# Sums of squares of the query heads: squares as the moving side, a selector of eight columns as weights

### What is the reference?

```python
def rms_norm(x, g):
    xf = x.astype(jnp.float32)
    y = xf * lax.rsqrt(jnp.mean(xf * xf, axis=-1, keepdims=True) + EPS)
    return (y * g.astype(jnp.float32)).astype(x.dtype)
...
        "qa": rope(rms_norm(qa.reshape(b, t, H_A, HEAD_DIM), q_norm_a), pos),
        "qb": rope(rms_norm(qb.reshape(b, t, H_B, HEAD_DIM), q_norm_b), pos),
```

### What was edited?

The squares of a query unit are split into a rounded high part (a new copy on ScalarE) and the rest (a new subtraction, on VectorE for MoBA units, on GpSimd for DSA units). TensorE multiplies both parts with a selector of 8 columns as weights, 288 columns moving, into one bank of 8 partitions a kind: two matmuls a unit in place of six, one slot after a MoBA unit and two slots after a DSA unit. After the last unit of a kind VectorE copies the 8x288 sums out (adding epsilon) in slot 13 or 18, TensorE transposes them in three pieces in the same slot, VectorE copies these in slot 14 or 19 and GpSimd takes the power there (13 and 17 before). The use of the scales stays where it was.

```diff
-POWER_SLOT, EXPAND_SLOT = {13: MOBA, 17: DSA}, {17: MOBA, 21: DSA}
+SUMS_SLOT, POWER_SLOT, EXPAND_SLOT = {13: MOBA, 18: DSA}, {14: MOBA, 19: DSA}, {17: MOBA, 21: DSA}
+SUM_DELAY = {MOBA: 1, DSA: 2}
...
# GpSimd, in slot u, behind the rotation of unit u - 2 and ahead of the power
+                if u - 1 in QUERY_UNITS[4:8]:
+                    i = index_among(u - 1, SCALED)
+                    pool.wait_ge(zsq_hi, index_among(u - 1, QUERY_UNITS) + 1)
+                    nc.gpsimd.tensor_tensor(sqlo[:, i % 2, :], act_tmp[:, i % 2, 0, :], sqhi[:, i % 2, :].bitcast(F32),
+                                            ALU.subtract).then_inc(zsq_lo, 1)
...
# ScalarE, behind the square
-                    if i >= 2:
-                        act.wait_ge(zms_done, i - 1)
+                    if u in QUERY_UNITS:
+                        j = index_among(u, QUERY_UNITS)
+                        if j >= 2:
+                            act.wait_ge(zsq_lo, j - 1)
+                            act.wait_ge(qsum_done, j - 1)
+                        else:
+                            act.wait_ge(zms_done, j + 1)
                     nc.scalar.activation(act_tmp[:, i % 2, 0, :], z, ACT.Square).then_inc(zsq_ready, 1)
                     act.wait_ge(zsq_ready, i + 1)
+                    if u in QUERY_UNITS:
+                        nc.scalar.activation(sqhi[:, i % 2, :], act_tmp[:, i % 2, 0, :], ACT.Copy).then_inc(zsq_hi, 1)
...
# VectorE, in slot u, behind the slot's search and softmax steps and ahead of the eviction of unit u
+                if u in SUMS_SLOT:
+                    kind = SUMS_SLOT[u]
+                    dve.wait_ge(qsum_done, 4 * kind)
+                    nc.vector.tensor_scalar(qsum[:], ps[Q_BANK[kind]][0:HEADS, 0:N], EPS, None, ALU.add).then_inc(qsum_ready, 1)
                 if u in POWER_SLOT:
                     kind = POWER_SLOT[u]
-                    dve.wait_ge(zms_done, len(NORMED) + 4 * kind)
+                    dve.wait_ge(qsum_T, kind)
                     for r, c0, c1 in ((P, 0, 2 * HEADS), (NS_TOK, 2 * HEADS, 3 * HEADS)):
-                        ins = nc.vector.tensor_scalar(qms[0:r, kind - 1, c0:c1], ps[Q_BANK[kind]][0:r, c0:c1], EPS, None, ALU.add)
+                        ins = nc.vector.tensor_copy(qms[0:r, kind - 1, c0:c1], ps[Q_BANK[kind]][0:r, C_TURNED + c0:C_TURNED + c1])
                     ins.then_inc(qms_ready, 1)
+                if u - 1 in QUERY_UNITS[0:4]:
+                    i = index_among(u - 1, SCALED)
+                    dve.wait_ge(zsq_hi, index_among(u - 1, QUERY_UNITS) + 1)
+                    nc.vector.tensor_tensor(sqlo[:, i % 2, :], act_tmp[:, i % 2, 0, :], sqhi[:, i % 2, :].bitcast(F32),
+                                            ALU.subtract).then_inc(zsq_lo, 1)
...
# TensorE, in slot u, behind unit u
-                if u - 1 in SCALED[len(NORMED):]:
...
-                    for t in (0, 2, 1):
-                        r = P if t < 2 else NS_TOK
-                        ins = nc.tensor.matmul(bank[0:r, t * HEADS:(t + 1) * HEADS], act_tmp[:, i % 2, 0, t * P:t * P + r],
-                                               c_(C_QSEL + (4 * k + j) * HEADS, HEADS), start=j == 0 and t == 0, stop=j == 3 and t == 1)
-                    ins.then_inc(zms_done, 1)
+                for kind in (MOBA, DSA):
+                    if u - SUM_DELAY[kind] in QUERY_UNITS[4 * kind - 4:4 * kind]:
+                        n = index_among(u - SUM_DELAY[kind], QUERY_UNITS)
...
+                        pe.wait_ge(zsq_lo, n + 1)
+                        select = qsel[:, n * HEADS:(n + 1) * HEADS]
+                        nc.tensor.matmul(sums, select, sqhi[:, i % 2, :], start=n % 4 == 0, stop=False)
+                        nc.tensor.matmul(sums, select, sqlo[:, i % 2, :], start=False, stop=n % 4 == 3).then_inc(qsum_done, 1)
+                if u in SUMS_SLOT:
+                    kind = SUMS_SLOT[u]
+                    pe.wait_ge(qsum_ready, kind)
+                    for t in range(3):
                         r = P if t < 2 else NS_TOK
+                        ins = nc.tensor.transpose(ps[Q_BANK[kind]][0:r, C_TURNED + t * HEADS:C_TURNED + (t + 1) * HEADS],
+                                                  qsum[:, t * P:t * P + r], cst[0:HEADS, C_ID:C_ID + HEADS])
+                    ins.then_inc(qsum_T, 1)
```

More of the change, by code:

```diff
@@ L203 @@
 N_ROOTS = 2
-POWER_SLOT, EXPAND_SLOT = {13: MOBA, 17: DSA}, {17: MOBA, 21: DSA}
+SUMS_SLOT, POWER_SLOT, EXPAND_SLOT = {13: MOBA, 18: DSA}, {14: MOBA, 19: DSA}, {17: MOBA, 21: DSA}
+SUM_DELAY = {MOBA: 1, DSA: 2}
+C_TURNED, C_EXPANDED = 320, 352
 HALF_HD = HD // 2
@@ L272, in build @@
         roots, _ = sb("roots", [P, N_ROOTS, N], at=blk(16))
+        sqhi, _ = sb("sqhi", [P, 2, N], F32R, at=blk(41))
+        sqlo, _ = sb("sqlo", [P, 2, N], F32R, at=blk(18))
         masksb, _ = sb("masksb", [NS_TOK, NK_S], BF16, at=blk(43))
@@ L306, in build @@
         rinv = new("rinv", [P, 4 * N_STEPS])
+        qsel = new("qsel", [P, 2 * 4 * HEADS], F32R)
+        qsum = new("qsum", [HEADS, N])
         qms = new("qms", [P, 2, 3 * HEADS])
@@ L358, in build @@
             "qms_ready rq_ready rq_ps rcol_ready minus_half".split()]
+        qsel_ready, zsq_hi, zsq_lo, qsum_done, qsum_ready, qsum_T = [sem(s) for s in
+            "qsel_ready zsq_hi zsq_lo qsum_done qsum_ready qsum_T".split()]
         keys_apart, keys_twice = sem("keys_apart"), sem("keys_twice")
@@ L410, in sample_columns @@
             return ap.rearrange(order, b=N_SEQ, m=4, s=2, t=N_NEW)[:, s]
+        QUERY_UNITS = list(range(U_QB, U_QA + 4))
         def z_bank(u):
@@ L976, in _ @@
             nc.vector.tensor_copy(expb[:], c_(C_EXP, 2 * P, NS_TOK)).then_inc(masks_ready, 1)
+            nc.vector.tensor_copy(qsel[:], c_(C_QSEL, 2 * 4 * HEADS)).then_inc(qsel_ready, 1)
             vp = first["P"]
@@ L1082, in _ @@
                     hs = c_(C_HSEL, HEADS).unsqueeze(1).to_broadcast([P, 2, HEADS])
-                    expanded = ps[Q_BANK[kind]][:, 4 * HEADS:6 * HEADS].rearrange("p (g h) -> p g h", g=2)
+                    expanded = ps[Q_BANK[kind]][:, C_EXPANDED:C_EXPANDED + 2 * HEADS].rearrange("p (g h) -> p g h", g=2)
                     link(nc.vector.tensor_tensor(rsel[:], expanded, hs, ALU.mult))
@@ L1429, in _ @@
                     unit(vp + u, ps[z_bank(u)], normed)
-                if u - 1 in SCALED[len(NORMED):]:
[L1431 to L1436, removed]
-                    for t in (0, 2, 1):
+                for kind in (MOBA, DSA):
+                    if u - SUM_DELAY[kind] in QUERY_UNITS[4 * kind - 4:4 * kind]:
+                        n = index_among(u - SUM_DELAY[kind], QUERY_UNITS)
+                        i = index_among(u - SUM_DELAY[kind], SCALED)
+                        sums = ps[Q_BANK[kind]][0:HEADS, 0:N]
+                        if n == 0:
+                            pe.wait_ge(zroot_ready, len(NORMED))
+                            pe.wait_ge(qsel_ready, 1)
+                        pe.wait_ge(zsq_lo, n + 1)
[6 more added lines that the diff above has]
+                    for t in range(3):
                         r = P if t < 2 else NS_TOK
-                        ins = nc.tensor.matmul(bank[0:r, t * HEADS:(t + 1) * HEADS], act_tmp[:, i % 2, 0, t * P:t * P + r],
-                                               c_(C_QSEL + (4 * k + j) * HEADS, HEADS), start=j == 0 and t == 0, stop=j == 3 and t == 1)
-                    ins.then_inc(zms_done, 1)
+                        ins = nc.tensor.transpose(ps[Q_BANK[kind]][0:r, C_TURNED + t * HEADS:C_TURNED + (t + 1) * HEADS],
+                                                  qsum[:, t * P:t * P + r], cst[0:HEADS, C_ID:C_ID + HEADS])
+                    ins.then_inc(qsum_T, 1)
                 if u in EXPAND_SLOT:
@@ L1445, in _ @@
                     for g in range(2):
-                        ins = nc.tensor.matmul(ps[Q_BANK[k + 1]][:, (4 + g) * HEADS:(5 + g) * HEADS],
+                        ins = nc.tensor.matmul(ps[Q_BANK[k + 1]][:, C_EXPANDED + g * HEADS:C_EXPANDED + (g + 1) * HEADS],
                                                c_(C_EXP + g * P, P, NS_TOK), rq[0:NS_TOK, k, 2 * HEADS:3 * HEADS],
```

### What does the profiler show before the change?

How to read it: one execution, slowest core, us unless ns; L and a number is a source line. 1 busy time by engine, 2 the same in 40 slices (tenths; PEclk the granted TensorE clock), 3 DMA queues, 4 the chain that set the end, 5 groups by cost and what they waited for, 6 DMA issues and landing times.

```text
span 631.6 us, 13052 instructions
## 1 busy us (share of the span) xinstructions
PE 624.0 (99%) x4804; PEld 606.7 (96%) x4804; DVE 417.1 (66%) x751; ACT 296.2 (47%) x480; POOL 137.1 (22%) x194
## 2 busy tenths in 40 slices
PE   8999999999999998999999999999999999999998
PEld 6899999999999998988889899999999999999998
DVE  5865656566555468799999849877656566574441
ACT  7644434344433345554744657554435353443330
POOL 1577775000011217663200000360000000000000
PEclk9999999999999999999999999999999999999999
DMA  8767676545545536634232325535454545546430
GB/s 321 273 224 240 209 227 209 180 144 166 190 147 173 193 127 195 219 128 139 81 134 85 117 68 173 185 112 195 138 171 162 168 164 167 158 158 204 164 107 20
DMA packets 34908, 104.79 MB, mean 166 GB/s; under 512 B 6065, under 2 KB 8753, under 8 KB 34865
## 3 DMA queue, kind: packets, MB, share of 16 engines
q1 hardware_dynamic: 30960, 98.50, 46.9%
q0 software_dynamic: 3616, 4.73, 2.6%
q10 hardware_dynamic: 288, 0.99, 0.4%
HBM read 100.21 MB, written 1.70 MB: 161 GB/s over the span
## 4 chain that ended last, share of the span: by engine, by line
PE 93%; DVE 2%; DMA 2%; ACT 1%; SPq 1%; POOL 0%; issue 0%; ACTq 0%
PE ps L1207 29%; PE ps L1209 28%; PE ps L1208 28%; PE ps L1333 2%; DMA x<-in_x 1%; PE ps L1405 1%; PE ps L1364 1%; PE ps L1439 1%; PE ps L1395 1%; DMA tmp<-qi 1%; DVE wlo L856 1%; PE ps L1323 1%; SPq L489 1%; ACT whi L624 0%; PE ps L1216 0%
## 5 line engine op out<-in xcount | busy, mean ns | idle before, releaser
L856 DVE TENSOR_TENSOR wlo<-raw,whi 128x1024 fp32r<-128x1024 f32 (+2 forms) x180 | 217.9, 1215 | 115.5 <-ACT whi L624 115.3
L1207 PE MATMUL ps<-nhi,whi 128*128 128x288 f32 (+1 forms) x944 | 282.9, 300 | 0.4 <-DVE kv L1110 0.4
L1208 PE MATMUL ps<-nlo,whi 128*128 128x288 f32 (+1 forms) x944 | 278.5, 295 | 0.0
L1209 PE MATMUL ps<-nhi,wlo 128*128 128x288 f32 (+1 forms) x944 | 277.6, 294 | 0.0
L624 ACT ACTIVATE whi<-raw 128x1024 fp32r<-128x1024 f32 (+2 forms) x180 | 181.1, 1029 | 122.8 <-PE ps L1209 115.5
L1207 PEld LDWEIGHTS ps<-nhi,whi 128*128 128x128 f32 (+1 forms) x944 | 176.6, 187 | 4.6 <-issue 2.7
L1209 PEld LDWEIGHTS ps<-nhi,wlo 128*128 128x128 f32 (+1 forms) x944 | 177.3, 188 | 0.0
L1208 PEld LDWEIGHTS ps<-nlo,whi 128*128 128x128 f32 (+1 forms) x944 | 176.9, 187 | 0.3
L1207 PE MATMUL ps<-hhi,whi 128*128 128x288 f32 x336 | 99.5, 296 | 0.0
L1208 PE MATMUL ps<-hlo,whi 128*128 128x288 f32 x336 | 99.1, 295 | 0.0
L1209 PE MATMUL ps<-hhi,wlo 128*128 128x288 f32 x336 | 98.8, 294 | 0.0
(11 more groups left out here) (188 smaller groups left out, 673.1 us busy)
## 6 DMA issues: line engine op xcount, KB each, us to landing
raw<-in_weights SPq DMA_DIRECT2D x164, 512.0 KB, 3.5
raw<-in_weights SPq DMA_DIRECT2D x16, 384.0 KB, 3.6
raw<-in_weights SPq DMA_DIRECT2D x4, 256.0 KB, 5.2
kt<-in_cache_kidx_a POOLq DMA_DIRECT2D x32, 32.0 KB, 3.0
kt<-in_cache_k_b POOLq DMA_DIRECT2D x16, 64.0 KB, 3.4
kt<-in_cache_k_a POOLq DMA_DIRECT2D x32, 32.0 KB, 3.1
vb_pg<-in_cache_v_b POOLq DMA_DIRECT2D x16, 64.0 KB, 3.2
cst<-in_constants ACTq DMA_DIRECT2D x1, 948.0 KB, 7.7
```

Source lines behind the costliest of these rows:

```text
L856: nc.vector.tensor_tensor(wlo[:, v % NU, 0:nk, 0:w], raw[:, v % NR, 0:nk, 0:w], whi[:, v % NU, 0:nk, 0:w].bitcast(F32), ALU.subtract).then ...
L1207: nc.tensor.matmul(out[0:w, 0:N], h, hi, start=start and i == 0, stop=False)
L1208: nc.tensor.matmul(out[0:w, 0:N], h, lo, start=False, stop=False)
L1209: ins = nc.tensor.matmul(out[0:w, 0:N], l, hi, start=False, stop=stop and done is not False and i == len(ks) - 1)
```

### How fast was the old version?

| what | before |
|---|---|
| median of 3 runs | 633.75 us |
| profiled execution | 633.28 us, span 631.6 us |
| TensorE busy | 624.0 us (99%), 93% of the chain that ended last |
| VectorE busy | 417.1 us (66%) |
| ScalarE busy | 296.2 us (47%) |
| GpSimd busy | 137.1 us (22%) |
| 271 to 279 us: TensorE, VectorE busy | 8.00, 7.60 of 8 us |
| 287 to 295 us: TensorE, VectorE busy | 8.00, 7.72 of 8 us |
| 295 to 303 us: TensorE, VectorE busy | 8.00, 7.69 of 8 us |
| 303 to 311 us: TensorE, VectorE busy | 8.00, 7.79 of 8 us |
| granted TensorE clock | 1.00 throughout |

### What was expected?

TensorE was taken to bound the kernel, VectorE nearly as full. TensorE was to leave slot 18 4.7 + 1.6 + 0.2 = 6.5 us later, the 2.0 us saving already swallowed by waits: 640.0 us, 636.0 to 643.0.

### Did it help?

New time over old: 1.0228, so slower.

The changed kernel takes 649.14 us (median of 6 runs, 646.77 to 649.54) against 634.0 us (6 runs, 633.67 to 634.67): 1.0228 times as long, 95% interval 1.0212 to 1.0244, or 15.1 us more. Two of the six executions took 646.8 and 646.9 us, the other four 649.1 to 649.5; the profile is of one of the four. In the profiled execution (649.07 us, span 647.4 us) all of it has come about by the end of slot 18: what follows there on TensorE began at 298.91 us before and begins at 314.92 us now, 16.0 us later, and the rest of the span is 332.5 us long where it was 332.7 us.

The account below looks back on a forecast made before the run.

Parts of the forecast that it names:

- Slower, because TensorE stops for other engines: Whole kernel: TensorE waits inside its own queue; slower by over 0.2%, chance 0.88, at 640.0 us.
- The saving: TensorE's matmuls: 4.8 us become 2.2 us, less six transpositions of 0.1 us; about 2.0 us gained if nothing waits.
- The power on GpSimd comes too late for VectorE: GpSimd's power, a slot later: ends near 288 us, VectorE wanted the scales at 286.64 us; about 1.4 us late.
- TensorE loses the lead of 4.7 us that it had on VectorE: Slot 18: TensorE must wait for VectorE's copy of the DSA sums; lead from 298.91 to 303.59 us lost.
- VectorE reaches slot 18's copy about 1.6 us later: Slot 18: late power and late logits delay VectorE's copy of the DSA sums by about 1.6 us.
- the last one on GpSimd: Last DSA subtraction, behind a rotation at 294.47 us: TensorE wants it after unit 17, stops, hands VectorE logits late.

Follow-up runs that it names:

- the reordered kernel: Changed kernel, all instructions kept, reordered on GpSimd, VectorE and TensorE, MoBA transpositions still in slot 13: 637.77 us, 1.006 times the kernel before.
- the run with all the other moves: Changed kernel with VectorE's and TensorE's reordering, MoBA transpositions in slot 13, GpSimd's subtractions and power left behind the rotation: 645.07 us, 1.0172 times the kernel before.

### Why the prediction named the right side and missed the size

The main cause: the change makes TensorE wait inside its own queue for new results of VectorE and GpSimd, 11.1 us in six places that had no wait before (3.5 us the longest), with some 13 us of its work at the lower clock behind three of them. With all the instructions of the change kept and only their order altered so that TensorE finds those results ready, the kernel took 634.66 us in place of 649.14, against 634.16 before. How the loss divides between the waits and the clock behind them was not separated cleanly.

- **Slower, because TensorE stops for other engines: right.** The forecast was 640.0 us, 636.0 to 643.0; measured were 649.14 us. The saving was put at 2.0 us: six matmuls of 0.60 us together give way in each unit to two of about 0.14 us each, and six transpositions are added. It is there: in the altered order, with the clock at 1.00, TensorE is busy for 622.1 us against 624.0 before. As forecast, waits took that gain away.
- **The power on GpSimd comes too late for VectorE: right, and larger.** Forecast was an end near 288 us, about 1.4 us late where the scales are first used. It ended at 293.5 us, and VectorE, by then some 4.5 us late itself, stood 2.38 us for it.
- **TensorE loses the lead of 4.7 us that it had on VectorE: right, but mostly not in slot 18.** It came to that slot's transpositions at 313.1 us in place of 298.91, 14.2 us late already, waited 1.5 us there, and went on at 314.92 us, just behind VectorE's copy. With GpSimd's subtraction and power moved ahead of its rotation, and nothing else, it waited 6.2 us in that place.
- **"VectorE reaches slot 18's copy about 1.6 us later": the step that failed.** It came 10.9 us later than the place had been reached before (314.48 in place of 303.59 us at the eviction behind the copy). The forecast added the lost lead, VectorE's delay and 0.2 us for the transpositions: 4.7 + 1.6 + 0.2 = 6.5 us. With 10.9 us for the delay the same sum gives 15.8 us, and TensorE was 16.0 us late: the sum was right in form and this term was too small. The prediction took VectorE's old times as given, shifted only by the late power and late logits. But VectorE needs TensorE's units and logits, so stops of TensorE, the early ones too, come back: VectorE was 4.3 us late already at unit 10 (261.87 in place of 257.60 us), for which it waited 3.79 us in place of 2.02, and it waited 3.04 us for logits in slot 18, where it had not waited before.
- **Missing from the sum: the MoBA subtractions on VectorE.** Of the subtractions only the last one on GpSimd was named as a stop of TensorE. That stop came, 3.5 us; an earlier one for GpSimd, 1.8 us in slot 15, was not named. For VectorE TensorE waited 2.6 us in slot 9 and 1.4 us in slot 12. In slot 9 VectorE evicted unit 8 only at 253.06 us, behind a reciprocal of 1.94 us, and began the subtraction at 255.08 us, behind a split of weights of 1.73 us; TensorE had ended unit 9 at 253.7 us. In slot 12 the subtraction stood behind 2.9 us of weighted sums.
- **Missing from the sum: the clock.** The prediction has no term for it. It fell to the lower level behind waits of 2.6, 1.8 and 3.5 us, for about 13.2 us of work, and half of that, 6.6 us, is lost. The busy time bears this out: 628.6 us in the change, 622.1 us with the same instructions in the altered order at a clock of 1.00, 6.5 us less. Added to 11.1 us of waits and 0.7 us by which unit 9 already ended later (253.7 against 253.0 us), less the 2.0 us saved, this is 16.4 us; TensorE was 16.0 us late at the end of slot 18. This counts where TensorE's time went, not what would come back. Taken away by itself the lower clock is worth less: with matmuls that nobody reads in the three waits the clock read 1.00 there and the kernel took 646.19 us, 3.0 us less, with an interval that overlaps the change's; a later wait grew to 2.2 us and had its own fall of the clock. The Trainium skill, "TensorE: Matmul & The Clock Gate", section "Terms", puts the penalty at the throttled time times one minus the ratio of the clocks, which gives an estimate of 6.6 us here. The 6.5 us of busy time agree with it for TensorE's own work; as a gain to be had the measured time does not agree, with 3.0 us, and a later wait that grew is where some of the rest went.
- **The load of the added work is not the cause.** The eight copies, eight subtractions and two copies of 8x288 put on the kernel before, with TensorE left as it was, took 634.01 us (0.9995 times the kernel before, 0.9986 to 1.0005).

The saved 2.0 us don't show in the time even in the altered order (634.66 us): two waits of 1.3 us for VectorE and GpSimd are left there. Whether a further move would free them was not tried.

### What carries over to other kernels?

Here the engine that bounds the kernel paid for a new handoff by where the handoff stood in its queue (649.14 us in one order, 634.66 in another), not by the work that the other engine did for it: look at how far the giver runs behind at that place, for every new wait, also the short ones early in the stage. When two engines feed each other, don't carry one of them through the sum on its old times, since each stop of the first delays the second and comes back. Before saving matmuls on an engine that runs ahead of a nearly full one, see whether the full one can follow; otherwise the saving is spent waiting.

### What did the runs show of the hardware that was not expected?

The granted clock fell to its lower level behind single waits of a few microseconds: of 2.6, 1.8 and 3.5 us in the change (some 3.4, 3.4 and 6.8 us at 0.50), and of 2.4 us in the reordered kernel. Behind the change's waits of 1.4 and 1.5 us it stayed at 1.00. The length of a wait alone does not decide it: behind a wait of 1.9 us in slot 9 of the run with GpSimd's subtraction and power moved ahead of its rotation it stayed at 1.00 (first two rows), though 1.8 us had been enough in the change; behind one of 2.0 us in slot 13 of the run with all the other moves it fell (last row):

```profile
255.00:257.00 2.00, 0.93 (x9) 0.90 (x10) 2.00 (x3) 1.53 (x3) 1.86 (x3) 1.00 0.94 293
257.00:259.00 2.00, 2.00 (x17) 2.00 (x16) 1.13 (x2) 1.33 (x5) 1.16 (x3) 1.00 0.74 252
...
278.00:282.00 4.00, 4.00 (x24) 3.91 (x24) 3.14 (x9) 0.00 (x1) 1.95 (x4) 0.73 0.39 139
```

The columns are us, busy time (instructions) of TensorE, its weight loads, VectorE, ScalarE and GpSimd, then the granted clock, the DMA share and GB/s.

A copy out of a bank by VectorE can be such a wait: with GpSimd's subtraction and power moved ahead of its rotation and nothing else changed, TensorE stood 6.2 us for the copy of the sums, and the clock was at 0.50 from 307 to 312 us (same columns):

```profile
301.00:307.00 6.00, 0.65 (x5) 0.41 (x4) 5.76 (x23) 3.02 (x9) 1.36 (x3) 0.93 0.50 160
307.00:312.00 5.00, 4.16 (x27) 3.80 (x28) 3.71 (x12) 0.00 (x0) 1.04 (x1) 0.50 0.32 102
```

The Trainium skill, "TensorE: Matmul & The Clock Gate", section "Loop structure matters more than you think", has VectorE's copy out of the bank as harmless to the clock where the next matmuls follow at once; the rows show the other case, in which the next instruction of TensorE needs that copy.
